# A tenth weight buffer at the start of the experts, and the last expert added through a one-hot product

### Which function is being tuned?

```python
def run_layer(x, silu_cond, lw, rope, ctx):
    sh1, sc1, g1, sh2, sc2, g2 = modulation(silu_cond, lw['w_mod'], lw['b_mod'])
    out, ctx_tensors = token_mixer(modulate(x, lw['norm1'], sh1, sc1), lw, rope, ctx)
    x = x + g1 * out
    x = x + g2 * moe_ffn(modulate(x, lw['norm2'], sh2, sc2), lw)
    return x, ctx_tensors

def moe_ffn(h, lw):
    ...
    gates = jnp.sum(jax.nn.one_hot(idx, N_EXPERTS, dtype=F32) * w[..., None], axis=1)
    act = jax.nn.silu(jnp.einsum('nd,edf->nef', xt, lw['w_gate'])) * jnp.einsum('nd,edf->nef', xt, lw['w_up'])
    y = jnp.einsum('nef,efd->nd', act * gates[..., None].astype(act.dtype), lw['w_down'])
    return y.reshape(b, t, d)
```

### Which lines change?

- The gate weights of expert 2 get a tenth buffer, in two halves that are free from the mixer's last addition on: `modb[:, 2]` and the end of `gen`. They are loaded then. The up and down weights of expert 2, and all later weights, move one buffer on (`slots_of`), so that the load of expert 3's gate is issued right after the scatter.
- g2 lay in `modb[:, 2]`; it is now loaded behind the last expert's down weights (`gate2_in`).
- The gathered rows (`results`) now lie in buffers 4 and 5. The gathers start when expert 14's rows are stored and the last expert's up weights are in; `y_scr` holds zeros for the first block of the last expert.
- The last expert's down weights are loaded in two halves with a semaphore each. Its first block isn't stored and gathered: a one-hot matrix with the weights (made and turned beside expert 0) is multiplied with its result on TensorE, and VectorE adds the product from PSUM.
- The rows of the modulation are summed for eight units at once and stored by one transfer (`mod_rows`, `rows_store`), instead of one by one.
- Ahead of the second layer 7 products (before: 21) are run on data that nothing reads, now without a wait.

```diff
+                sp.wait_ge(x_mid, 2 * NT * (L + 1))
+                for hf in range(2):
+                    sp.dma_start(spare[hf], a["w_exp_gate"][L, 2, :, :].rearrange("(p h k) n -> p h (k n)", p=P, h=2)[:, hf, :]
+                                 ).then_inc(spare_in, 16)
                 sp.wait_ge(h_ready, NT * (2 * L + 2))
-                expert(L, 2, 6, 0)
+                expert(L, 2, 6, 1)
                 sp.wait_ge(rt_log, L + 1)
-                expert(L, 2, 6, 1)
+                expert(L, 2, 7, 2)
                 sp.wait_ge(route_ready, L + 1)
                 sp.wait_ge(e_gather, 2 * (L + 1))
                 sp.wait_ge(x_put, 16 * 2 * NT * (L + 1))
...
-                for row, dst, s in ((NE, xrow_o, xo_first), *((e, xrow[e % 3], x_got[e % 3]) for e in (2, 3, 4))):
...
-                expert(L, 2, 6, 2)
+                token_rows(NE, xrow_o, xo_first)
+                token_rows(2, xrow[2], x_got[2])
+                expert(L, 3, 8, 0)
+                token_rows(3, xrow[0], x_got[0])
...
+                s = slots_of(NE - 1)[2]
+                src = a["w_exp_down"][L, NE - 1, :, :].rearrange("(a p c) n -> p a (c n)", a=2, p=P)
+                for hf in range(2):
+                    sp.dma_start(weights[s][:, 2048 * hf:2048 * (hf + 1)], src[:, hf, :]
+                                 ).then_inc((down_half, landed[s])[hf], 16)
+                sp.wait_ge(mod_stored, 16 * (L + 1))
+                for cnd in range(2):
+                    sp.dma_start(modb[:, 2, cnd, :].rearrange("p (a n) -> p a n", a=2),
+                                 bc(mod_scr[L, 10:12, cnd, :], [P, 2, 512], 0)).then_inc(gate2_in, 16)
...
-                pool.wait_ge(x_mid, 2 * NT * (L + 1))
-                load_mod(L, 5, 2, gate_in)
...
-                pool.wait_ge(e_xT, NLOAD * (L + 1))
                 pool.wait_ge(y_all, L + 1)
+                pool.wait_ge(landed[0], landed_e(L, 0, NE // 3))
                 for t in range(NT):
                     for c in range(2):
                         pool.indirect_dma_start(results[:, t, c, :], None, y_scr[:, :],
...
+            def last_added(L, t, hf):
+                y0 = results[:, t, 0, 512 * hf:512 * (hf + 1)]
+                dve.wait_ge(last_out, NT * L + t + 1)
+                link(dve.tensor_tensor(y0, bank[2 + 2 * t + hf], y0, ALU.add))
+
+            def combine_first(L):
+                dve.wait_ge(gate2_in, 16 * 2 * (L + 1))
+                dve.wait_ge(last_out, NT * L + 1)
+                for hf in range(2):
+                    ins = dve.tensor_tensor(last_y[:, 512 * hf:512 * (hf + 1)], bank[2 + hf],
+                                            modb[:, 2, 0, 512 * hf:512 * (hf + 1)], ALU.mult)
+                link(ins)
+                link(into_x(0, last_y))
+                pair(L, 0)
+                gated(0)
+                into_x(0, results[:, 0, 0, :]).then_inc(x_done, 1)
+                pair(L, 1)
...
+            combine_first(DEPTH - 1)
+            for t in range(1, NT):
+                if t > 1:
+                    pair(DEPTH - 1, t)
+                for hf in range(2):
+                    last_added(DEPTH - 1, t, hf)
+                gated(t)
+                into_x(t, results[:, t, 0, :]).then_inc(x_done, 1)
...
                 if L > 0:
-                    pe.wait_ge(e_y, NE * L + 1)
-                    idle_products(21, 2)
+                    idle_products(IDLE_TURN, 0)
...
+                    down64(bank[1], aT, down_of(e), {0: (down_half, 16 * (L + 1)),
+                                                     2: (landed[sd], landed_e(L, sd, nth_load(e, 2)))}).then_inc(e_down, 1)
+                    pe.wait_ge(last_weights, L + 1)
+                    pe.wait_ge(e_y, n + 2)
+                    for t in range(NT):
+                        for u in range(2):
+                            ins = pe.matmul(bank[2 + 2 * t + u], lastP[64 * u:64 * u + 64, t, :],
+                                            ysb[0][64 * u:64 * u + 64, :], start=True, stop=True)
+                        ins.then_inc(last_out, 1)
```

More of the change, by code:

```diff
@@ L43 @@
 FAR = 10000.0
-NLOAD = NE - 1
-YS = [(NE + 2 - b) // 3 for b in range(3)]
+NLOAD = NE - 2
+XS = [len(range(s, NE, 3)) for s in (3, 4, 2)]
+IDLE_TURN = 7
+YS = [(NE + 1 - b) // 3 for b in range(3)]
 MODS = 12
@@ L289, in build @@
         Pm = g(NT * 2 * BLK).rearrange("p (t e s) -> p t e s", t=NT, e=2)
-        xrow = [g(512) for _ in range(3)]
+        lastP = Pm.rearrange("p t e s -> p t (e s)")
+        xrow = [g(512), gen[:, 7192:7704], g(512)]
         xT01 = g(2 * KC * BLK).rearrange("p (e k s) -> p e k s", e=2, k=KC)
@@ L294, in build @@
         aT = g(256).rearrange("p (k s) -> p k s", k=4)
-        ysb = [g(512) for _ in range(3)]
+        ysb = [g(512), g(512), gen[:, 7704:8216]]
         xrow_o = g(512)
-        aT_o = g(256).rearrange("p (k s) -> p k s", k=4)
+        aT_o = aT
         y_o = g(512)
@@ L300, in build @@
         rlog = y_o[:, 0:TOK]
-        sc, sel, rank, top, oh0, oh1, selm, pos, t48, idxa = [g(NT * NE) for _ in range(10)]
+        sc, sel, rank, top, oh0, oh1, selm, pos, t48, idxa = [ysb[0][:, NT * NE * i:NT * NE * (i + 1)] for i in range(10)]
         cmp1, cmp2 = gsil[:, 0:192], actb[:, 0:192]
@@ L304, in build @@
         cnt, novf, ovs, ob = g(16), g(16), g(16), g(16)
-        idxf, wsum, wrec = g(6), g(NT), g(NT)
-        results = gen[:, 0:2 * NT * D].rearrange("p (t c d) -> p t c d", t=NT, c=2)
+        idxf, wsum, wrec, wlast = g(6), g(NT), g(NT), g(NT)
+        assert off[0] <= 7192
+        spare = (modb[:, 2].rearrange("p a b -> p (a b)"), gen[:, 7192:9240])
+        results = S[:, 0:2 * NT * D].rearrange("p (t c d) -> p t c d", t=NT, c=2)
+        last_y = xT01.rearrange("p e k s -> p (e k s)")
         zeros = S[:, 7936:8192]
@@ L429, in build @@
         yg_in = [sem(f"yg_in{t}") for t in range(NT)]
+        last_onehot = sem("last_onehot")
+        last_turned = sem("last_turned")
+        last_weights = sem("last_weights")
+        last_out = sem("last_out")
         x_done = sem("x_done")
@@ L448, in landed_e, with slots_of, nth_load, rows_of @@
             return 16 * (loads_before(L, s) + SLOT_LOADS[L][s]) + (p + 1) * 16
+        def slots_of(e):
+            if e < 2:
+                return 3 * e, 3 * e + 1, 3 * e + 2
+            return (9, 6, 7) if e == 2 else tuple((3 * (e % 3) + i - 1) % 9 for i in range(3))
+        def nth_load(e, i):
+            return e // 3 - 1 if e > 2 and slots_of(e)[i] == 8 else e // 3
+        def rows_of(w, k):
+            return w[:, :].rearrange("p (k n) -> p k n", k=k)
+        def gate_and_up(e):
+            sg, su, _ = slots_of(e)
+            wg = [rows_of(weights[sg], KC)[:, k, :] for k in range(KC)] if sg < 9 else \
+                [rows_of(x, 4)[:, k, :] for x in spare for k in range(4)]
+            return wg, [rows_of(weights[su], KC)[:, k, :] for k in range(KC)]
+        def down_of(e):
+            return rows_of(weights[slots_of(e)[2]], 4)
         def gno(L, name):
@@ L604, in _, with behind @@
-                behind(0, 0)
-                with sp.Fori(0, 4) as p:
-                    for c in range(1, 4):
-                        behind(p, c)
+                token_rows(NE, xrow_o, xo_first)
+                token_rows(2, xrow[2], x_got[2])
+                expert(L, 3, 8, 0)
+                token_rows(3, xrow[0], x_got[0])
+                def behind(p, c, ahead=0):
+                    n = L * NE + c + 1
+                    follow = [(c + (3 * 3 + i + ahead) // 3, (i + ahead) % 3) for i in range(3)]
+                    sp.wait_ge(e_gate, p * 3 + n)
+                    further_done(p * 3 + c, gate_and_up=True)
+                    if c == 2:
+                        token_rows(4, xrow[1], x_got[1])
+                    else:
+                        e, part = follow[0]
+                        expert(L, p * 3 + e, slots_of(e)[part], part)
+                    e, part = follow[1]
+                    sp.wait_ge(e_up, p * 3 + n)
+                    expert(L, p * 3 + e, slots_of(e)[part], part)
+                    e, part = follow[2]
+                    sp.wait_ge(e_down, p * 3 + n)
+                    sp.wait_ge(v_pe, sp.snap(ov) * 4 + V0)
+                    expert(L, p * 3 + e, slots_of(e)[part], part)
@@ new lines, in _ @@
+                for c in range(3):
+                    behind(0, c, 1 if c < 2 else 0)
+                with sp.Fori(0, 3) as p:
+                    for c in range(3, 6):
+                        behind(p, c)
+                sp.wait_ge(e_gate, L * NE + NE - 3)
+                further_done(NE - 4, gate_and_up=True)
+                expert(L, NE - 1, slots_of(NE - 1)[0], 0)
+                sp.wait_ge(e_up, L * NE + NE - 3)
+                expert(L, NE - 1, slots_of(NE - 1)[1], 1)
+                sp.wait_ge(e_down, L * NE + NE - 3)
@@ L731, in _ @@
                     mean_root(o_ms, NT * L + t + 1, 64 + 4 * t, HH, o_rstd)
-                for b in range(2):
```

(136 more changed lines are left out.)

126 lines of the change are left out of this document (63 added, 63 removed).

### Where does the old version spend its time?

The page is one execution under the profiler, slowest core; times in us unless marked ns, Lnnn a source line. Parts: engine busy times, 40 slices in busy tenths (PEclk is TensorE's granted clock), DMA queues, the critical chain, the costliest instruction groups (busy, mean ns, idle before and its releaser), DMA issues.

```text
span 1453.6 us, 17665 instructions
## 1 busy us (share of the span) xinstructions
PE 1307.7 (90%) x6839; PEld 739.5 (51%) x6840; DVE 488.1 (34%) x887; ACT 318.8 (22%) x489; POOL 256.4 (18%) x229
## 2 busy tenths in 40 slices
PE   5999999999999977799999999998999998997772
PEld 2655455675546443345446554555654554553441
DVE  2425429762244110011144352586313521110003
ACT  2136426521001000000021662554100110000001
POOL 2820018630002000000038000673200010000001
PEclk9999999999999999999999999999999999999996
DMA  9896437543527899999973221576442669999994
GB/s 348 259 351 230 176 116 239 207 163 134 228 109 288 325 385 398 398 393 387 356 256 126 92 86 59 175 245 225 159 174 116 236 260 363 415 392 395 398 411 179
DMA packets 116799, 372.49 MB, mean 256 GB/s; under 512 B 18288, under 2 KB 33040, under 8 KB 100352
## 3 DMA queue, kind: packets, MB, share of 16 engines
q1 hardware_dynamic: 84816, 327.33, 59.5%
q0 software_dynamic: 7056, 24.05, 4.7%
q10 hardware_dynamic: 24864, 20.26, 4.4%
HBM read 341.93 MB, written 29.69 MB: 256 GB/s over the span
## 4 chain that ended last, share of the span: by engine, by line
PE 68%; DMA 19%; DVE 7%; issue 2%; ACT 2%; SPq 1%; ACTq 0%; POOL 0%; DVEq 0%; POOLq 0%
PE pG L1649 23%; PE pG L1641 10%; PE pS L1738 8%; PE pG L1893 6%; DMA ring<-in_w_exp_down_dram 6%; PE pG L1754 5%; DMA ring<-in_w_exp_gate_dram 3%; DMA ring<-in_w_exp_up_dram 3%; DMA hT_gen<-in_w_exp_up_dram 3%; PE pX L1579 2%; PE pX L1738 2%; DMA ring<-in_w_in_dram 2%; PE pG L1612 2%; DVE ring L1240 2%; DVE modb L1242 1%
## 5 line engine op out<-in xcount | busy, mean ns | idle before, releaser
L1649 PE MATMUL pG<-hT_gen,ring 128*128 128x384 f32 x1024 | 339.6, 489 | 1.6 <-ACT hT_gen L1001 1.6
L1649 PEld LDWEIGHTS pG<-hT_gen,ring 128*128 128x128 f32 x1024 | 191.8, 190 | 141.5 <-issue 13.7
L1738 PE MATMUL pS<-ring,hT_gen 128*64 128x256 f32 x1408 | 158.4, 380 | 25.3 <-DMA ring<-in_w_exp_up_dram 12.8
L1641 PE MATMUL pG<-ring,hT_gen 128*128 128x512 f32 (+1 forms) x384 | 151.7, 551 | 2.0 <-DVE hT_gen L1174 1.6
L1738 PEld LDWEIGHTS pS<-ring,hT_gen 128*64 128x64 f32 x1408 | 102.0, 137 | 87.1 <-DMA ring<-in_w_exp_up_dram 17.3
L1539 DVE TENSOR_TENSOR hT_gen<-pS,hT_gen 128x256 f32<-128x256 f32 x32 | 19.2, 601 | 368.9 <-PE pS L1738 368.9
L1641 PEld LDWEIGHTS pG<-ring,hT_gen 128*128 128x128 f32 x384 | 72.6, 193 | 72.2 <-issue 65.8
L1754 PE MATMUL pG<-ring,hT_gen 128*64 128x512 f32 x352 | 87.2, 640 | 17.6 <-issue 9.5
L755 POOL DMA_INDIRECT hT_gen<-y_scr,idx x12 | 11.4, 946 | 513.4 <-ACTq L1066 510.3
L1028 ACT COPY hT_gen<-pG 128x512 f32<-128x512 f32 x32 | 18.7, 585 | 298.9 <-PE pG L1754 298.9
L1893 PE MATMUL pG<-ring,hT_gen 128*128 128x512 f32 x192 | 83.1, 592 | 0.0
(11 more groups left out here) (282 smaller groups left out, 1608.2 us busy)
## 6 DMA issues: line engine op xcount, KB each, us to landing
ring<-in_w_mod_dram SPq DMA_DIRECT2D x24, 2048.0 KB, 8.2
ring<-in_w_exp_up_dram SPq DMA_DIRECT2D x22, 2048.0 KB, 32.9
ring<-in_w_exp_down_dram SPq DMA_DIRECT2D x22, 2048.0 KB, 34.0
ring<-in_w_exp_gate_dram SPq DMA_DIRECT2D x22, 2048.0 KB, 27.4
ring<-in_w_in_dram SPq DMA_DIRECT2D x20, 2048.0 KB, 8.3
modb<-in_w_exp_gate_dram SPq DMA_DIRECT2D x10, 2048.0 KB, 32.2
hT_gen<-in_w_exp_up_dram SPq DMA_DIRECT2D x10, 2048.0 KB, 35.2
rows_nw<-in_w_exp_down_dram SPq DMA_DIRECT2D x10, 2048.0 KB, 36.2
```

The source lines that it names most:

```text
L1641: ins = pe.matmul(ps[:, 0:width], hT[:, k, t * P:(t + 1) * P], w[:, k, 0:width], start=(k == 0), stop=(k == KC - 1))
L1649: ins = pe.matmul(ps[:, 0:TOK], w[:, k, c0:c0 + P], src[:, k, :], start=(k == 0), stop=(k == nk - 1))
L1738: ins = pe.matmul(dst[64 * hf:64 * hf + 64, 0:256], x[:, k, :], w[:, k, 256 * hf:256 * (hf + 1)], start=(k == 0), stop=(k == KC - 1))
```

### How fast was the old version?

| what | before |
|---|---|
| time, median of 3 (lowest to highest) | 1450.87 us (1449.16 to 1454.09) |
| the profiled execution: time, span | 1455.48 us, 1453.6 us |
| TensorE matmul busy | 1307.7 us, 90% |
| VectorE, ScalarE, GpSimd busy | 488.1, 318.8, 256.4 us |
| queue q1 (all weights), share of 16 DMA engines | 327.33 MB, 59.5% |
| HBM read, written | 341.93 MB, 29.69 MB |

### Did it help?

The edit saved 1.2% of the run time.

| what | before | after |
|---|---|---|
| time, median | 1451.63 us (4 runs, 1449.16 to 1454.09) | 1433.02 us (4 runs, 1432.31 to 1436.87) |
| ratio of the two | | 0.9879, 95% interval 0.9861 to 0.9898 |
| span of the profiled execution | 1453.6 us | 1430.9 us |

The change makes the kernel 18.6 us faster.

The account below looks back on a forecast made before the run. While the experts run, the weight stream at 395 GB/s was taken as the limit. Gains of 10.6 us (earlier stream), 5.6 (tails) and 1 (first down half) sum to 17 us, so 1434 us; range 1424 to 1445 us.

Parts of the forecast that it names:

- its even division: Experts' stages: a tenth buffer lets one 2.1 MB load go early, ending each layer's weight stream 5.3 us earlier, 10.6 in all.
- the idle stretch between 460 and 480 us: Just ahead of the first layer's experts: the DMA engines stand idle for 9.2 us, and one 5.3 us load fills it.
- The sums of modulation rows lie off the path: Summing the modulation rows was claimed to be off the path, so no gain was counted for it.
- The one-hot's making: Making the one-hot matrix for the last expert was claimed to lie off the path, so no cost was counted.
- The tails: Behind each layer's last down product: without store and gather on the path, gains of 3.5 and 2.1 us were left.
- A bare count of VectorE's passes: Tails: five passes for the first tile, four for each other, 1.22 us each; tails of 7.9 and 17.7 us.
- 4 us were taken back from each: Both tails: 6 MB at 395 GB/s take 16 us, the first product would be ready after about 11; 4 us off each gain.
- the 15.4 in the prediction: First layer's end in the kernel before: time of the first tile behind the last down product, 15.4 us.
- The first down half, 1 us: Last down weights in two halves: the first half was claimed to gain 1 us more in all.
- the gathers' contention: Layer ends: gathers (3 MB) and g2 (1 MB) move beside and behind the last down weights (2 MB), costing 4 us each.

### Why was the prediction right in its sum, and wrong in four of its steps?

The kernel went from 1451.6 to 1433.0 us, a ratio of 0.9879 (0.9861 to 0.9898). 1434 us had been forecast.

Two parts of the change gave most of this. The weights stream earlier: with one load put back behind the scatter the changed kernel took 1438.1 us, 5.0 us more, and between the profiles the two experts' stages are 10.4 us shorter. And the last expert's rows no longer go through HBM: with that undone the kernel took 9.9 us more. A third part, the sums of the modulation's rows, is worth 2.5 us by the medians. The three runs add up to 17.4 of the 18.6 us, though such parts need not add.

**The main cause in the experts' stages: the weights stream earlier.** While the experts run, the 16 DMA engines are full, so for most of the stage TensorE can't run ahead of its weights. The change lets one 2.1 MB load more go out before and around the scatter. The prediction gave 5.3 us to each layer, 10.6 in all; the profiles show 8.7 + 1.7 = 10.4 us. That the sum came out is luck: its even division was wrong, and each layer missed it for a reason of its own.

*Where the load went.* The prediction meant to fill the idle stretch between 460 and 480 us. Of its 9.2 us 8.0 are still idle (DMA share 0.54 before, 0.60 after). The load went out mostly ahead of it: SyncE issues expert 2's first weights at 439.50 us and not at 445.76, and the DMA engines' idle time from 440 to 460 us falls from 2.6 to 0.8 us (DMA share 0.87 before, 0.96 after).

*More than one load in the first layer.* The new order also puts four row transfers ahead of the first load behind the scatter, where there were eight. The timeline of the DMA queue of SyncE, first before, then after:

```profile
474.48 5.96 SPq L588 DMA_DIRECT2D hT_gen<-x_scr  x8
480.48 0.59 SPq L527 DMA_DIRECT2D rows_nw<-in_w_exp_down_dram  x1
```

```profile
474.24 2.79 SPq L565 DMA_DIRECT2D hT_gen<-x_scr  x4
477.07 0.58 SPq L561 DMA_DIRECT2D rows_nw<-in_w_exp_gate_dram  x1
```

The stream restarts 3.4 us earlier. With 5.3 us for the load that would make the 8.7 us of this layer, but moving only the load back cost 6.6 us here, so how much is left for the row transfers stays open.

The stream doesn't bound this layer to its end any more. The last weights that TensorE waits for are these:

```profile
563.93 37.00 DMA ring<-in_w_exp_up_dram
```

They are in at 600.93 us, 134.3 us after the stage's start; with the one load moved back the same weights came 140.9 us after it, and these are the 6.6 us. From there to the last down product's end at 714.03 us the chain holds no transfer: TensorE is the limit for 113 us. TensorE waited for weights only 3.0 us in this whole stage, so more lead would gain little here; no run tried it.

*Almost nothing in the second layer.* There experts 1 and 2 each have a further block. A lead can be kept only while there are free buffers: TensorE is held up by the extra blocks, all buffers fill, and the stream waits for TensorE in both kernels. SyncE's waits for a further block's products (in total, times, longest; the changed kernel has one more, of 16.7 us, ahead of expert 4's rows), and the window in which the stream ran dry (last two columns: DMA share, GB/s), first before, then after:

```profile
SPq L527 <- PE pX L1738: 31.8, 2, 16.6
...
1225.00:1235.00 10.00, 8.57 (x72) 5.14 (x74) 1.09 (x3) 0.39 (x1) 0.00 (x0) 1.00 0.83 296
```

```profile
SPq L561 <- PE pX L1838: 15.9, 1, 15.9
...
1213.00:1220.00 7.00, 5.69 (x44) 2.98 (x42) 1.02 (x2) 0.38 (x1) 0.00 (x0) 1.00 0.47 123
```

The changed kernel's stream stands idle for 0.53 x 7 = 3.7 us there, that of the kernel before for 1.7. With the further blocks left out of both kernels the second layer's stage gained 8.6 us instead of 1.7, and the two kernels lay 25.5 us apart instead of 18.6. With the one load moved back, this layer lost only 1.0 us. So the missing part was lost behind the further blocks. The idle time alone is less than what is missing; where the rest went isn't shown.

**"The sums of modulation rows lie off the path": wrong.** The modulation's rows (scales, shifts and g vectors) come in parts that VectorE adds up. It did so unit by unit between the levels of the recurrence, and waited for the parts' landing, 7.2 us at one place behind the last level; TensorE's next products came behind that. With this part of the change alone the kernel went from 1451.4 to 1448.9 us (1.2 to 7.1 us faster by the interval), and TensorE's waits in the second layer's levels fell from 8.5 to 5.5 us. The step failed because only the busy time of the sums was looked at (0.2 us each), not what VectorE waits for before them, nor the addition behind each sum, which took 1.2 to 1.3 us at three of the second layer's eight. The page's groups put such time down to the engine behind: the wait shows as TensorE waiting for VectorE. How much of the mixer's 5.7 us between the two profiles is spread between executions isn't settled. The one-hot's making, which the same sentence put off the path, cost next to nothing: three products, 0.48 us, in each layer's chain.

**The tails: right in kind, wrong in their division.** A tail is what comes behind a layer's last down product; the 384 tokens are worked on in three tiles of 128 rows. A bare count of VectorE's passes had given a gain of 7.5 us for the first layer's end and 6.1 for the last; 4 us were taken back from each for the gathers and g2 beside the last down weights, which left 3.5 and 2.1. The second layer's end gained 5.1 us (23.8 to 18.7, where the bare count said 17.7): there VectorE works almost without a gap from the first one-hot product on, and g2 and the gathers cost next to nothing.

The first layer's end gained 4.1 us up to the first tile's sum (16.2 to 12.2 us; the 15.4 in the prediction took VectorE's last pass as 0.46 us, and it runs 1.23), but only 1.9 us up to the next row products. There the last down product isn't what is waited for: expert 14's block is stored beside the full weight stream in 6.94 us (the last block took 2.38 us before, when the stream was over), and only then do six gathers start, 1.2 us apart, the last landing 10.38 us after its issue. The changed program lets ScalarE scale the rows of all three tiles before the first tile's norm, so it stands at that last gather although VectorE has the first tile ready at 726.18 us. ScalarE's norm begins here:

```profile
728.23 1.04 ACT L919 ACTIVATE hT_gen<-xs 128x1024 f32<-128x1024 f32 x1
```

That is 2.0 us of waiting where the kernel before had 0.03. TensorE, idle for 7.35 us by then, also came back at the lower clock (0.50 from 731 to 735 us), and its eight turns of the first tile took 1.97 us instead of 1.09. The prediction had the gathers' contention, but not that they start late behind that store, nor who waits for the last of them. The Trainium skill ("DMA: Bandwidth & Descriptors", section "Queues, rings and completion order") says that each DMA engine takes turns between the queues that have work, a packet at a time; the 6.94 us against 2.38 us for the same kind of store agree with that.

With the last expert's block stored and gathered as before, the kernel took 9.9 us more, 5.0 and 4.6 us at the two ends by its profile. The net gain of the first layer's end is less than 5.0 us, since in that run this end is 25.8 us long and not the 22.7 of the kernel before. Its trace shows two places for these 3.1 us: the block's store took 4.30 us instead of 2.38, and ScalarE began the first norm 1.9 us after the tile was ready instead of 0.03. Neither was tried alone.

**The first down half, 1 us: not found.** The last down weights come in two halves so that the last product may begin on the first. In both layers that product starts behind VectorE's copy of its other operand, not behind a transfer. In the kernel before it did start on the transfer in the first layer, at 718.80 us, but VectorE's copy had ended only at 718.55, so little was to be had. What the halves alone are worth was not measured.

**Why the sum was right all the same.** Its errors cancelled, which is luck. The modulation rows gave 2.5 us that weren't in it and the last tail 3 us more than was counted, while the first layer's end and the halves gave less; the experts' part was too small in one layer and too large in the other.

### What carries over to other kernels?

When a stage is bound by its weight stream, fill the idle stretch before it with one more load, and look first whether the lead can be kept: wherever the compute engine is the limit for a while, all buffers fill and any lead beyond them is gone. Such a stage can also stop being bound by its stream on the way: look in the chain where the last transfer stands. Before a small operation of an engine is called free, look at what it waits for and what stands behind it in the same engine's order. In a tail behind a full stream, find the last small transfer that everything else waits for; it shares the engines with the bulk, and takes a multiple of its usual time (6.94 against 2.38 us here).

### What did the runs show of the hardware that was not expected?

A small transfer is slow behind or beside the full weight stream, and in this kernel it was slowest on the stream's own queue. In the changed kernel expert 4's rows go into a part of the tenth buffer, so they are fetched only behind expert 2's gate products. Put on SyncE's queue behind the weight loads at 496.60 us, they landed 28.07 us later, and TensorE stood still for the last 13.7 us of that; a block's store on ScalarE's queue beside the same stream landed in 6.94 us. The Trainium skill ("DMA: Bandwidth & Descriptors", section "Queues, rings and completion order") says that on each engine the descriptors of one queue are consumed in the order of the ring, which fits. The stall seems to have cost little, because the stream went on meanwhile and TensorE still had to wait 2.6 us for the weights that were in at 600.93 us; no run took the stall away. A window of the kernel after: TensorE does little, having stood still since 511 us, and is granted 1.2 GHz (0.50), while the DMA engines are full (1.01).

```profile
516.00:526.00 10.00, 1.28 (x6) 1.14 (x6) 0.12 (x1) 0.00 (x0) 0.00 (x0) 0.50 1.01 329
```
